# Weight splitting, key-stationary attention values and reordered block products in a fused RWKV-7 / MLA layer

## What was changed

- Raw chunks 3 to 9 of `w_z` land in a third buffer, `w_stage`, and are fetched once the chunk before has its low part. GpSimd makes the high parts only; VectorE makes the low parts, one at each of eight places in its program. The order on ScalarE and VectorE in a round of projections is altered (`exps`, `clamped`, `grown`, and an activation on one column that calls for the Ln table ahead of time).
- Value products and their evacuations are moved ahead among the own-token products.
- Attention takes the values (128 x 64) as the stationary operand and the probabilities (128 x 128) as the moving one, two heads at a time into the two halves of the partitions, so the output is already transposed. Reciprocals of the row sums are spread by eight small products with the identity, and multiplied in on the way out; the four transposes of the normed output are gone. Rows substituted between heads are two in place of three.
- The MLA output product stands in one piece behind the first group of block products; the first value and key transposes (`natural_v(0)`, `natural_a(0)`) of the scan stand behind the second and third group; the evacuation of the MLA product stands earlier on VectorE.
- The load of `w_o_mla` is issued earlier.

```diff
+
+        STAGED = 3
+
+        def raw(w):
+
+            return w_stage if w >= STAGED else w_raw[w % 2]
...
 for w in range(2, NZ):
-    sp.wait_ge(s_pj, w - 1)
-    sp.dma_start(w_raw[w % 2][:], a["w_z"][w]).then_inc(s_w[w % 2], 16)
-    if w >= 7:
-        store_l(sp, sp, w - 7)
+    if w < STAGED:
+        sp.wait_ge(s_pj, w - 1)
+    elif w == STAGED:
+        sp.wait_ge(s_left, WA_LEFT)
+    else:
+        sp.wait_ge(s_wl, w)
+    sp.dma_start(raw(w)[:], a["w_z"][w]).then_inc(s_w[w % 2], 16)
+    if w == 7:
+        store_l(sp, sp, 0)
+for c in (1, 2):
+    store_l(sp, sp, c)
...
+sp.dma_start(w_uv[:], a["w_uv"]).then_inc(s_cst, 16)
 load_own(2)
 sp.dma_start(w_uq[:], a["w_uq"]).then_inc(s_small, 16)
 load_own(3)
-sp.dma_start(w_uv[:], a["w_uv"]).then_inc(s_cst, 16)
...
+sp.wait_ge(s_sc, NH // 2)
+sp.dma_start(wo_mla[:], a["w_o_mla"]).then_inc(s_wo, 16)
...
-sp.wait_ge(s_sc, NH // 2)
-sp.dma_start(wo_mla[:], a["w_o_mla"]).then_inc(s_wo, 16)
 sp.wait_ge(s_ev, EV["qT"] + 1)
 sp.dma_start(lnw[:], a["ln_w"].partition_broadcast(P)).then_inc(s_ln, 16)
 sp.dma_start(lnb[:], a["ln_b"].partition_broadcast(P)).then_inc(s_ln, 16)
-sp.wait_ge(s_gm[1], 2)
+sp.wait_ge(s_gm[1], 1)
...
...
 for w in range(2, NZ):
     pool.wait_ge(s_w[w % 2], 16 * (w // 2 + 1))
     pool.wait_ge(s_pj, w - 1)
-    nc.gpsimd.tensor_copy(w_hi[w % 2][:], w_raw[w % 2][:]).then_inc(s_wh, 1)
-    pool.wait_ge(s_wh, w + 1)
-    nc.gpsimd.tensor_tensor(w_lo[w % 2][:], w_raw[w % 2][:], w_hi[w % 2][:].bitcast(F32), ALU.subtract).then_inc(s_wl, 1)
+    nc.gpsimd.tensor_copy(w_hi[w % 2][:], raw(w)[:]).then_inc(s_wh, 1)
...
         evac_l(c - 1)
-    exps(c)
+    nc.scalar.activation(stat[:, 61:62], eps[:, 0:1], ACT.Ln)
     if c < RC - 1:
         part_mix(v_chunk(c))
-    if c == 1:
-        evac_l(c - 1)
     act.wait_ge(s_rc, c + 1)
     ach(act, nc.scalar.activation(rn[:], rn[:], ACT.Ln))
     nc.scalar.activation(rn[:], rn[:], ACT.Exp, scale=-0.5, bias=eps[:, 2:3]).then_inc(s_rr, 1)
+    exps(c)
+    if 0 < c < RC - 1:
+        evac_l(c - 1)
     if c == RC - 1:
         act.wait_ge(s_ze, KV_CHUNK + 1)
         nc.scalar.activation(csq[:], zs[:, 1:T + 1], ACT.Square).then_inc(s_cs, 1)
     act.wait_ge(s_b, c + 1)
     nc.scalar.activation(iclr[:], iclr[:], ACT.Identity, scale=col("k_a", c), bias=nka[:, c:c + 1]).then_inc(s_ic, 1)
...
 def evac_p(hd):
     act.wait_ge(s_pt, 2 * hd + 2)
     if hd >= 2:
-        act.wait_ge(s_pv, hd - 1)
+        act.wait_ge(s_pv, hd // 2)
     nc.scalar.activation(pT[:, hd % 2, 4:8, :], ps[(2 * hd + 1) % 3].rearrange("p (i q) -> p i q", q=OWN),
                          ACT.Copy).then_inc(s_pe[1], 1)
-exp(0)
-for hd in range(NH):
-    if hd + 1 < NH:
-        exp(hd + 1)
-    evac_p(hd)
-
-for step in range(2):
-    if step:
-        act.wait_ge(s_tr, TR["o"])
-        nc.scalar.activation(oT[:], ps[0].rearrange("p (k q) -> p k q", q=OWN), ACT.Copy).then_inc(s_ev, 1)
-    for b in range(4):
-        act.wait_ge(s_gm[step], b + 1)
-        src = ps[4 * step + b][(BL if step == 0 else 0):(CH if step == 0 else BL), :].rearrange("p (n t) -> p n t", t=BL)
-        dst = x11g[BL:CH, 16 * b:16 * b + 16, :] if step == 0 else xall[0:BL, 16 * b:16 * b + 16, BL:CH]
-        nc.scalar.activation(dst, src, ACT.Copy).then_inc(s_gea[step], 1)
+for c in range(RC):
+    exp(2 * c)
+    exp(2 * c + 1)
+    evac_p(2 * c)
+    evac_p(2 * c + 1)
+
+act.wait_ge(s_tr, TR["o"])
+nc.scalar.activation(osum[:], ps[1].rearrange("p (k q) -> p k q", q=OWN), ACT.Copy).then_inc(s_ev, 1)
+def evac_blocks(step, b):
+    act.wait_ge(s_gm[step], b + 1)
+    src = ps[4 * step + b][(BL if step == 0 else 0):(CH if step == 0 else BL), :].rearrange("p (n t) -> p n t", t=BL)
+    dst = x11g[BL:CH, 16 * b:16 * b + 16, :] if step == 0 else xall[0:BL, 16 * b:16 * b + 16, BL:CH]
+    nc.scalar.activation(dst, src, ACT.Copy).then_inc(s_gea[step], 1)
...
 def natural_v(i):
     act.wait_ge(s_tv, i + 1)
+    if i == 0:
+        act.wait_ge(s_br, 1)
...
+for b in range(4):
+    evac_blocks(0, b)
+evac_blocks(1, 0)
+nc.scalar.activation(uown_hi[:], uown[:, :, 1:OWN + 1], ACT.Copy).then_inc(s_wh, 1)
+round_gate(0)
+evac_blocks(1, 1)
 natural_v(0)
+evac_blocks(1, 2)
 natural_a(0)
+evac_blocks(1, 3)
 for i in range(NT):
     natural_kb(i, 0)
...
+lo(2)
...
+def grown(c):
     nc.vector.tensor_tensor(k_of(c), k_of(c), by_chunk(einv[:]), ALU.mult).then_inc(s_ek, 1)
 for c in range(RC):
     scale(k_chunk(c))
+    lo(k_chunk(c) + 2)
     mix(k_chunk(c), None)
     sums(c)
     lo_squares(c)
...
         normed_keys_and_cosines()
     if c < RC - 1:
         scale(v_chunk(c))
+    clamped(c)
+    if c < RC - 1:
         mix(v_chunk(c), av[:, :, 1, c, :])
-    clamped(c)
-    if c == RC - 1:
+        lo(v_chunk(c) + 2)
+    else:
         scale(KV_CHUNK)
     normed(c)
     scaled(c)
+    grown(c)
...
     dve.wait_ge(s_sc, hd + 1)
...
 def evac_p(hd):
     dve.wait_ge(s_pt, 2 * hd + 1)
     if hd >= 2:
-        dve.wait_ge(s_pv, hd - 1)
+        dve.wait_ge(s_pv, hd // 2)
     nc.vector.tensor_copy(pT[:, hd % 2, 0:4, :], ps[2 * hd % 3].rearrange("p (i q) -> p i q", q=OWN)).then_inc(s_pe[0], 1)
 row_max(0)
 for hd in range(NH):
     if hd + 1 < NH:
         row_max(hd + 1)
+    if hd == NH - 1:
+        dve.wait_ge(s_ex, NH)
+        nc.vector.reciprocal(stat[:, 32:40], stat[:, 16:24]).then_inc(s_on, 1)
     evac_p(hd)
     first = ROWS_BEFORE_SCORES + ROWS_OF_HEAD * hd
     substitute(range(first, min(first + ROWS_OF_HEAD, BL - 1)))
     if first < BL - 1 <= first + ROWS_OF_HEAD:
         nc.vector.tensor_copy(zt[:], xs[:, 0].rearrange("p s t -> p t s")).then_inc(s_xd, 1)
-dve.wait_ge(s_ex, NH)
-dch(dve, nc.vector.reciprocal(stat[:, 32:40], stat[:, 16:24]))
-dve.wait_ge(s_pv, NH)
-nc.vector.tensor_tensor(on[:].rearrange("p (h v) -> p h v", v=VD), ps[3].rearrange("p (h v) -> p h v", v=VD),
-                        stat[:, 32:40].unsqueeze(2).to_broadcast([P, NH, VD]), ALU.mult).then_inc(s_on, 1)
+dve.wait_ge(s_ev, EV["o"])
+dve.wait_ge(s_pv, RC)
+nc.vector.tensor_tensor(oT[:], ps[3].rearrange("p (k q) -> p k q", q=OWN), osum[:], ALU.mult).then_inc(s_on, 1)
 for step in range(2):
     for b in range(4):
+        if (step, b) == (1, 1):
+            dve.wait_ge(s_br, 1)
+            nc.vector.tensor_copy(y_mla[:], two(0)).then_inc(s_on, 1)
         dve.wait_ge(s_gm[step], b + 1)
         src = ps[4 * step + b][CH + (BL if step == 0 else 0):CH + (CH if step == 0 else BL), :].rearrange("p (n t) -> p n t", t=BL)
         dst = x11g[CH + BL:P, 16 * b:16 * b + 16, :] if step == 0 else xall[CH:CH + BL, 16 * b:16 * b + 16, BL:CH]
         nc.vector.tensor_copy(dst, src).then_inc(s_ged[step], 1)
-dve.wait_ge(s_br, 1)
-nc.vector.tensor_copy(y_mla[:], two(0)).then_inc(s_on, 1)
...
-def attend(hd):
-    pe.wait_ge(s_pe[0], hd + 1)
-    pe.wait_ge(s_pe[1], hd + 1)
+def attend(c):
+    for g in range(2):
+        pe.wait_ge(s_pe[g], 2 * c + 2)
     for i in range(NT):
-        ins = mm(ps[3][:, hd * VD:(hd + 1) * VD], pT[:, hd % 2, i, :], vm[:, i, hd * VD:(hd + 1) * VD], start=(i == 0), stop=(i == NT - 1))
+        for e in range(2):
+            hd = 2 * c + e
+            ins = mm(ps[3][head(e), c * OWN:(c + 1) * OWN], vm[:, i, hd * VD:(hd + 1) * VD], pT[:, e, i, :],
+                     start=(i == 0), stop=(i == NT - 1))
     ins.then_inc(s_pv, 1)
-pe.wait_ge(s_ev, EV["qT"] + 1)
-pe.wait_ge(s_ev, EV["bonus"])
...
+def spread_reciprocals():
+    pe.wait_ge(s_on, 1)
+    pe.wait_ge(s_pe[1], NH - 1)
+    for hd in range(NH):
+        ins = mm(ps[1][head(hd % 2), hd // 2 * OWN:(hd // 2 + 1) * OWN], stat[:, 32 + hd:33 + hd].to_broadcast([P, VD]), ident,
+                 start=True, stop=True)
+    ins.then_inc(s_tr, 1)
+
+pe.wait_ge(s_ev, EV["qT"])
 pe.wait_ge(s_q1, ONES_SET)
 pe.wait_ge(s_krd, 32)
-pe.wait_ge(s_kve, NH + NT)
 scores(0)
-for hd in range(NH):
-    if hd + 1 < NH:
-        scores(hd + 1)
-    transpose_p(hd)
-    if hd:
-        attend(hd - 1)
-attend(NH - 1)
+scores(1)
+for c in range(RC):
+    for hd in (2 * c, 2 * c + 1):
+        transpose_p(hd)
+        if hd + 2 < NH:
+            scores(hd + 2)
+    if c == RC - 1:
+        spread_reciprocals()
+    attend(c)
 pe.wait_ge(s_vcol, 48)
 pe.wait_ge(s_xgl, 32)
 pe.wait_ge(s_ex, NH)
+pe.wait_ge(s_ev, EV["o"])
 for b in range(4):
     if b == 3:
-        pe.wait_ge(s_on, 1)
+        pe.wait_ge(s_on, 2)
     for n in range(16 * b, 16 * b + 16):
         for m in range(2):
             r = CH * m
             ins = mm(ps[b][r + BL:r + CH, (n % 16) * BL:(n % 16 + 1) * BL], l21s[r:r + BL, n, :], x11g[r:r + BL, n, :], start=True, stop=True)
     ins.then_inc(s_gm[0], 1)
 pe.wait_ge(s_x22l, 32)
-BRANCH_AFTER = (range(0, 2), range(2, 5), range(5, 5), range(5, 8))
-for b in range(4):
-    pe.wait_ge(s_gea[0], b + 1)
-    pe.wait_ge(s_ged[0], b + 1)
-    if b == 0:
-        for k in range(RC):
-            ins = nc.tensor.transpose(ps[0][:, k * OWN:(k + 1) * OWN], on[:, k * P:(k + 1) * P], ident)
-        ins.then_inc(s_tr, 1)
```

(99 more changed lines are left out.)

## What the kernel has to compute

```python
u = rms_norm(x, norm_mix); proj = u @ w_in
z_rwkv, c_q, c_kv, k_rope, gate_a, gate_b = split(proj)
z_rwkv = z_rwkv + (prev - z_rwkv) * mu                 # token shift
zr, zk, zv, zw, za, zg = split(z_rwkv)
# y_a: state = state*w + (state@a) b^T + v k^T, y = state @ r, 8 heads of 64, then norm, bonus, gate, @ w_o_rwkv
# y_b: causal attention, 8 heads, keys of 64 + 32 (rope), values of 64:
s = (q_nope @ k_nope.T + q_rope @ k_rope.T) * 96 ** -0.5 ; p = softmax(mask(s)); o = p @ v
y_b = o.reshape(S, 512) @ w_o_mla
h = x + (sigmoid(gate_a) * y_a + sigmoid(gate_b) * y_b) @ w_out
h = h + square(relu(rms_norm(h) @ w_ff_up)) @ w_ff_down
out = rms_norm(h, norm_final)
```

## Where the time went without the edit

| what | before |
| --- | --- |
| time, median of 3 runs | 524.68 us (523.03 to 526.29) |
| the profiled execution, its own time | 525.55 us |
| its span, slowest core | 523.7 us |
| TensorE matmul busy | 477.9 us (91%) |
| VectorE / ScalarE / GpSimd busy | 326.5 / 289.2 / 80.8 us |
| mean granted TensorE clock, cores | 0.960 to 0.976 |

### One profiled run, no edit

The page is one execution under the profiler, slowest core; times in us unless marked ns, Lnnn a source line. Parts: engine busy times, 40 slices in busy tenths (PEclk is TensorE's granted clock), DMA queues, the critical chain, the costliest instruction groups (busy, mean ns, idle before and its releaser), DMA issues.

```text
span 523.7 us, 9659 instructions; the slowest of 8 cores (514.9 to 523.7 us)
## 1 busy us (share of the span) xinstructions
PE 477.9 (91%) x4098; PEld 350.4 (67%) x4098; DVE 326.5 (62%) x505; ACT 289.2 (55%) x403; POOL 80.8 (15%) x60
## 2 busy tenths in 40 slices
PE   0999999994999979899888999999988999999995
PEld 0658677773777746477854877878874467777773
DVE  2997858597777479695414143444345859878842
ACT  4946853918488493533314356555526458666631
POOL 1011233332020000001003033333450000000000
PEclk9999899997899997999958799999999999999999
DMA  8911010131043593007724135292029999999501
GB/s 195 294 41 41 3 66 13 41 71 40 11 90 112 168 299 79 0 1 181 164 101 162 61 121 221 86 389 96 3 76 315 342 339 318 347 343 330 240 0 40
DMA packets 35533, 76.53 MB, mean 146 GB/s; under 512 B 26497, under 2 KB 26497, under 8 KB 31329
## 3 DMA queue, kind: packets, MB, share of 16 engines
q1 hardware_dynamic: 35490, 75.92, 45.3%
HBM read 71.33 MB, written 3.67 MB: 143 GB/s over the span
## 4 chain that ended last, share of the span: by engine, by line
PE 67%; DVE 14%; ACT 9%; issue 5%; DMA 4%; SPq 1%; POOL 0%; DVEq 0%; ACTq 0%
PE bank L1351 13%; PE bank L1903 9%; PE bank L1881 5%; PE bank L1748 5%; PE bank L1886 3%; PE bank L1684 3%; PE bank L1849 3%; PE bank L1627 2%; PE bank L1702 2%; PE bank L1699 2%; DVE xs L424 2%; PE bank L1668 2%; DVE xprod L422 2%; DMA xT<-in_xT 2%; PE bank L1391 1%
## 5 line engine op out<-in xcount | busy, mean ns | idle before, releaser
L1351 PE MATMUL bank<-u_hi,w_hi 128*128 128x512 f32 x160 | 67.5, 422 | 12.5 <-DVE u_lo L963 12.5
L1274 DVE TENSOR_TENSOR ff_lo<-ff,ff_hi 128x1024 fp32r<-128x1024 f32 x56 | 64.9, 1220 | 13.8 <-ACT ff_hi L889 13.8
L889 ACT ACTIVATE ff_hi<-ff 128x1024 fp32r<-128x1024 f32 x56 | 54.7, 1049 | 22.0 <-PE bank L1903 16.2
L1351 PE MATMUL bank<-u_hi,w_lo 128*128 128x512 f32 x160 | 65.4, 409 | 0.0
L1351 PE MATMUL bank<-u_lo,w_hi 128*128 128x512 f32 x160 | 65.3, 408 | 0.0
L1351 PEld LDWEIGHTS bank<-u_hi,w_hi 128*128 128x128 f32 x160 | 31.7, 198 | 25.9 <-issue 18.8
L578 POOL TENSOR_TENSOR wgate_lo<-wgate,wgate_hi 128x512 fp32r<-128x512 f32 x24 | 34.2, 1454 | 80.0 <-ACT wgate_hi L815 80.0
L1351 PEld LDWEIGHTS bank<-u_lo,w_hi 128*128 128x128 f32 x160 | 31.5, 197 | 7.6
L1351 PEld LDWEIGHTS bank<-u_hi,w_lo 128*128 128x128 f32 x160 | 31.5, 197 | 7.5 <-issue 0.5
L560 POOL CAST w_hi<-w_raw 128x1024 fp32r<-128x1024 f32 x8 | 10.4, 1298 | 107.3 <-DMA w_raw<-in_w_z 107.3
L1209 DVE TENSOR_TENSOR grow<-bank,cst 64x256 f32<-64x256 f32 x30 | 12.7, 422 | 22.5 <-PE bank L1702 22.3
(11 more groups left out here) (319 smaller groups left out, 1062.4 us busy)
## 6 DMA issues: line engine op xcount, KB each, us to landing
ff<-in_w_ff_up SPq DMA_DIRECT2D x8, 2048.0 KB, 11.7
ff<-in_w_ff_down SPq DMA_DIRECT2D x8, 2048.0 KB, 12.7
wgate<-in_w_gate SPq DMA_DIRECT2D x8, 1024.0 KB, 5.9
w_raw<-in_w_z SPq DMA_DIRECT2D x10, 512.0 KB, 3.9
xT<-in_xT SPq DMA_DIRECT2D x8, 512.0 KB, 11.5
wout<-in_w_out SPq DMA_DIRECT2D x2, 2048.0 KB, 14.8
own_slot<-in_w_own SPq DMA_DIRECT2D x3, 1024.0 KB, 6.1
wo_mla<-in_w_o_mla SPq DMA_DIRECT2D x1, 2048.0 KB, 12.7
```

Of the source, the lines that this page charges most:

```text
L889: nc.scalar.activation(ff_hi[n % FF_HIS][:, piece], ff[n % FF_SLOTS][:, piece], ACT.Copy).then_inc(s_wh, 1)
L1274: nc.vector.tensor_tensor(ff_lo[n % FF_SLOTS][:, piece], ff[n % FF_SLOTS][:, piece], ff_hi[n % FF_HIS][:, piece].bitcast(F32), ALU.subtrac ...
L1351: ins = mm(ps[2 * b + g], st[b][:, k, :], mv[:, k, t], start=(k == 0 and m == 0), stop=(k == KD - 1 and m == 2))
```

## Measured

Faster: a run takes 2.9% less time than it did.

| what | before | after |
| --- | --- | --- |
| runs of an undisturbed chip | 523.03 to 526.93 us | 508.34 and 511.71 us |
| ratio after / before, 95% interval | | 0.971 (0.9624 to 0.9797) |
| median span of undisturbed cores | 517.8 us (8 cores) | 502.8 us (6 cores) |

The change makes the kernel faster by 2.9% (2.0 to 3.8%), about 15 us. The plain median of the changed kernel's four runs is 523.94 us, because in three of them, the profiled one among them (cores 6 and 7, 0.921 and 0.912), two cores of one die ran at a lower granted clock, which is why its rows here are of core 4 (507.9 us, clock 0.972) and its medians are of cores 0 to 5.

A forecast was written before the change was run, and what follows sets the result against it. It took TensorE as nearly always busy in the projections, with its largest wait on the VectorE-ScalarE chain, and VectorE as delaying the scan; 2 + 4 + 5 + 1 = 12 us off 524.7 gave 512.7, predicted as 513 us, range 505 to 522.

The forecast's parts named there:

- The step on the projections: First projections: a shorter ScalarE chain, lengthened by added low parts, saves 2 us of TensorE's largest wait, 4.9 us.
- The price of the low parts on VectorE: First projections: VectorE gets about 1.22 us for each of eight weight chunks; GpSimd loses 2.77 us per chunk.
- The strongest way to the slower side: Projections: VectorE's low parts add 9.8 us and delay weights, heads don't overlap, only the blocks' 5 us gained: 529.5 us.
- The step on attention: Attention: value products of a head pair overlap in part, so a third of 13.8 us goes, about 4 us.
- The spreading of reciprocals: Attention: its added cost and the removed transposes of the output are taken as even.
- The step on the block products: Block products: an early MLA copy and gaps filled with transposes give about 5 us, less lower-clock running 1 us.
- the hold of the MLA copy: Block products: from this copy to the next product VectorE holds the scan's start back by 4.75 us; about 5 us gained.
- the clock: Block products: granted clock is 0.75; products that run less at the lower clock give 1 us.

## Afterwards

### Why the forecast came out near, with its terms wrong

The forecast was 513 us, 12 us less than before, in a range of 505 to 522 us; about 15 us came. The sign was right and the sum near, but the terms were 2 (projections), 4 (attention) and 6 us (block products), and measured are 9.5, 0.9 and 1.1 (with the scan behind them 1.9), besides 3.1 us in a stage that it did not count.

**The main cause: the new order of the projection rounds.** Between two projections VectorE and ScalarE hand data back and forth. Before, ScalarE did the decay exponentials and the value part ahead of the inverse key norm, and VectorE did its value mix ahead of the clamping that this norm needs. VectorE waited 12.3 us for the norm, and TensorE stood without a matmul for 7.6 us of the 160.2. With this order alone changed, and the low parts still on GpSimd, the projections took 150.8 us instead of 160.2, and the kernel 0.983 (0.981 to 0.985) of its time before. With ScalarE's half of it alone they took 157.8, with VectorE's half alone 157.3 us: the chain is short only when both engines put the norm first. A part of the 9.4 us is the place of GpSimd's low parts, which the order moves too: in the old order two of four groups of prefix sums met one, in the new order one. Where VectorE makes the low parts in both kernels compared, the order took the projections from 155.9 to 149.7 us: 6.2 us are its own.

**The step on the projections (2 of 4.9 us) failed.** The forecast took the largest single wait of TensorE, 4.9 us, for all that a shorter chain could return, and counted 2 of it. It went wrong in two ways. The chain sets the length of every round, not of one: rounds of VectorE took 28.0 and 29.5 us (core 2), against 25.9 and 26.0 us (core 4) after the change, where TensorE works without a gap and so sets them. All gaps of TensorE fell from 7.6 to 1.2 us. And a gap cost more than its own length: another 3.6 us are busy time, 153.1 against 149.5 us for the same matmuls, since the granted clock was at its lower level for 6.8 to 17.1 us of the stage before and for 3.4 us or none after. On core 2 of the kernel before, TensorE waited from 122.8 to 127.7 us and its clock was low from 123.4 to 133.6 us. That such waits bring the fall is argued from their order in time, and from the runs with fewer gaps having fewer falls; no run tested it by itself.

**The price of the low parts on VectorE, 1.22 us each, was right; that they lengthen the chain was not.** Taking them away from GpSimd gave time back, which the forecast left out: 16 prefix sums took 5.9 us beside GpSimd's work on a weight chunk and 3.0 us alone, and of the 4.9 us that TensorE waited before for the low part of the squared keys (`rn_lo`), 2.9 are this. The timeline of before, core 2, GpSimd:

```profile
122.36 1.04 POOL L560 CAST w_hi<-w_raw 128x1024 fp32r<-128x1024 f32 x1 [9.25 <-DMA w_raw<-in_w_z]
123.48 2.38 POOL L562 TENSOR_TENSOR w_lo<-w_raw,w_hi 128x1024 fp32r<-128x1024 f32 x1
```

and VectorE, whose product TensorE waited for until 127.7 us:

```profile
120.62 5.93 DVE L1053 TENSOR_TENSOR_SCAN cum<-cum 128x64 f32<-128x64 f32 x16 [1.01 <-ACT cum L653]
126.47 1.19 DVE L1046 TENSOR_TENSOR rn_lo<-rn,av_r 128x1024 fp32r<-128x1024 f32 x1
```

The shortest, median and longest of these 16, in ns:

```profile
L1053 DVE TENSOR_TENSOR_SCAN cum<-cum x16: 256/265/2356, 120.6 to 126.3; 128x64 f32<-128x64 f32 x16
```

The same in the second round of the changed kernel (core 4), where only GpSimd's cast meets them:

```profile
85.79 3.82 DVE L1073 TENSOR_TENSOR_SCAN cum<-cum 128x64 f32<-128x64 f32 x16 [1.01 <-ACT cum L666]
```

So one prefix sum lasted 2.36 us, as long as the subtraction (2.38 us), and one 1.08 us beside the cast. About 2.1 of the 2.9 us go with the low part; 0.8 us stay with the cast, which GpSimd kept. The Trainium skill, page "SBUF — State Buffer", section "Who interferes with whom", says that a VectorE instruction with two SBUF inputs contends with a GpSimd instruction that reads SBUF, and that the lock on the pair of ports that they share is exclusive; the trace agrees, with 5.93 against 3.02 us. With the weight part alone changed the projections took 155.9 us, 4.3 less; added to the new order it gave 1.1 us there and nothing measurable in the kernel, since TensorE had no gap left. But with the staged buffer and the low parts back on GpSimd they took 155.6 us, 4.9 more than changed: the staging needs VectorE's low parts, or it moves the collision onto the prefix sums of the second round (5.2 to 6.0 us there, on all eight cores).

**The strongest way to the slower side, 529.5 us, did not come.** It put VectorE on the chain throughout the projections and added eight low parts, 9.8 us, to it. They went into waits: VectorE waited 5.3 us for the norm in place of 12.3, and TensorE had no gap in 110 us. Even in the old order the low parts on VectorE made the projections 4.3 us shorter.

**The step on attention (4 us, from value products of two heads that overlap in part) had the right mechanism; what the row maxima took back was missing.** A pair of heads' value products takes 1.90 us, where one head took 1.73, or 3.46 for two. The chain of waits after, core 4 (start us, us, what):

```profile
216.77 1.90 PE bank L1616 x32
...
236.05 1.02 PE bank L1624 x16
237.08 1.75 PE bank L1616 x32
```

That is 4 x (3.46 - 1.90) = 6.2 us less of TensorE, more than the third of 13.8 us that was assumed (4.6, put as 4). The spreading of reciprocals takes 1.02 us, as the four transposes that went took 1.04: even, as was said. From the first transposes of probabilities to the block products time fell from 33.9 to 30.3 us. But 24 rows of the triangular substitution stood ahead of the first row maximum, where 22 had, on a VectorE that the faster stages ahead had left behind. Before, VectorE stood idle for 4.0 us until the first scores came (core 2); after, it was busy with rows for 2.9 us past them (core 4). So it took 7.7 us from the first scores to the first transposes, where there were 5.0. TensorE's clock fell in or right behind this wait (core 4: to the lower level from 210.2 to 213.6 us), for 3.4 or 6.8 us of attention on each of the six cores, where before the change it never did. With 21 rows ahead and three between heads the 7.7 us became 4.9, the clock stayed up, and attention took 35.6 us, 3.3 less than before the change.

The Trainium skill, page "TensorEngine Tiling (Array Packing)", section "When to Use Tiling", names this very swap, a moving operand of 64 columns made stationary for a factor of two by column tiling; the trace agrees nearly, with 3.46 / 1.90 = 1.8.

**The step on the block products (5 us for the hold of the MLA copy, 1 us for the clock) was too large.** The forecast took the 4.75 us from the start of this copy to the products that need VectorE's `lak` for time in which TensorE is held. It was idle for 2.4 us of it (0.96 + 0.69 + 0.76, core 2); the rest went to transposes and small products of the scan. From the end of the last product of the block part to the same products it went from 4.77 us (283.03 to 287.80 us) to 3.41 us (263.69 to 267.10), with 1.4 us idle (0.99 + 0.37, core 4): 1.0 us of idle time is gone. What holds it now, in the chain of waits after, core 4:

```profile
262.54 1.15 PE bank L1711 x64
...
263.72 0.69 DVE xall L1201
...
264.44 1.22 DVE uown_lo L1210
265.66 0.60 DVE wgate_lo L1206
...
266.29 0.77 DVE lak L1218 x2
```

The copy is gone, but the 1.22 us subtraction for the gates and the next one, 0.60 us, are still there: only the copy was taken off that queue, not the hold. From the first block product to those products, it fell from 30.6 to 27.5 us in all; the five kernels with other projection rounds and the old block part took 29.7 to 32.2 us, two more with the new one 28.1 and 28.2. The output product of 16 matmuls, which ran 0.93 us each in its first part before, still takes long:

```profile
249.04 9.84 PE bank L1692 x16
```

Before it had 3.71 + 4.43 + 2.79 = 10.9 us in three pieces. The mean granted clock was 0.78 to 0.85 in 239 to 267 us on the six cores, 0.77 before in the like stretch of core 2 (256 to 288 us): part of the time it was still at the lower level. Pauses of 1.1 and 2.6 us stand on TensorE among the first block products, where one of 4.2 us stood before, and no wait in the trace explains them. These stay open. No run here made the attention products or the block part alone, so what each gave is read from the stages. Together, and with the scan, from the first scores to the end of the kernel, they gave 3.8 us, from 304.7 to 300.9 us; with the weight part, the new order or both, and the old attention and block parts, it was 306.2 to 306.9 us. The forecast had 10.

**What was not counted: 3.1 us between keys and first scores.** Before, the query product waited for VectorE to take an own-token product out of its bank (`rT`), which stood behind rows of the substitution, 1.4 to 3.3 us on the eight cores; after, 0.4 to 0.8 us. Three value products stand ahead of it now, which is work that had to be done anyway. But the wait is only a part of the 3.1 us. Before, five of the eight cores had their clock at the lower level for 3.4 or 6.8 us here, and the stage took 33.0 to 35.4 us on them; the three others took 30.5 to 31.9 us. So core 3, with a wait of 2.2 us and a low stretch, took 33.0 us, and core 6, with a wait of 2.6 us and none, took 31.9. After, none of the six cores had a low stretch, and they took 30.2 to 30.6 us. With the old order of value products, this stage took 31.1 us on the median with both projection parts, and 30.6 us with ScalarE's half of the order alone, but 33.3 us with the whole order alone. So on a core where the wait was short and the clock stayed up, the old order (30.5 us) was 0.3 us from the new one. That the move of the value products is what keeps it so on every core is argued; no run here tried it by itself.

The nearness of the forecast is luck for the most part: attention and blocks with the scan were counted 7.2 us too high (10 against 2.8), projections 7.5 us too low, and the stage between keys and scores not at all.

### What to carry to other kernels

Where two engines pass data back and forth in a loop beside a third, measure how long a round takes each of them. If the third could do its round in less, its largest single wait says little of what a shorter chain is worth. Add up all its gaps, and look at its granted clock behind them: here 6.4 us of gaps went, and 3.6 us of busy time with them. Order both queues by what the other engine waits for; here either side alone returned a quarter to a third of what both did. And before a subtraction is given to a "free" GpSimd, or a buffer makes it start earlier, see which VectorE instructions with two SBUF inputs it will meet.

### What was not expected of the hardware

- 16 prefix sums of 128 x 64 took 3.02 us alone, 5.92 or 5.93 us when a GpSimd subtraction of 128 x 1024 (2.38 us) fell on them: longer by more than that subtraction lasts, with the cast of 1.04 to 1.15 us ahead of it. Two of the 16 bore it all: one lasted 1.08 us beside the cast and one 2.36 us beside the subtraction (core 2, before), the others 0.26 to 0.29 us each.
- Ln and the Exp right behind it each loaded a table, 1.28 us each, in every round, both before and after; called for early, the first of the two falls where ScalarE has time: it still waited 1.55 us for VectorE behind it.
- Pairs of 128 x 64 stationary operands that write different halves of the partitions took 1.90 us for 16 value products, 119 ns each; single ones of 128 x 128 with 64 moving columns took 216 ns (1.73 us for eight).
